# One block of 128 tokens is taken ahead of the other through an output projection, a normalization and the first expert scores

## The edit

Block 0 of the tokens goes through all four halves of `xo` first, is transposed, normalized and taken through head 0 of `pq` and its scores by itself, while block 1's part of the same work is put after it on the matrix engine and between the operations of block 0's list on VectorE. To let four halves of `xo` and the first half of `pq` be present at once, two of them are split into tiles of their own (`PARTS`: Br[4], Br[5] and Br[8], Br[9]) beside the three pairs of buffers `HL`. The first product of `pq` multiplies a weight tile's high part with high and low parts of the tokens in one matmul of 256 columns. The first list gives its 8 best experts to GpSimd as soon as they are known, the other 8 later. The second half of `pq` after the first is split behind this list instead of before it: `split_to(FIRST_PQ + 2)` on ScalarE, and the first `split_to(FIRST_PQ + 3 + h)` on VectorE, which takes two halves. In all lists the two lookups of indices are made in one operation each (`eq`, twice as wide). The final gain is fetched behind block 1's `scaled`.

```diff
-        eq = [Bf[1][:, 1024 + j * 256:1280 + j * 256].rearrange("p (k n) -> p k n", n=16) for j in range(2)]
+        eq = Bf[1][:, 1024:1536].rearrange("p (c k n) -> p c k n", c=2, n=16)
         si = Bf[1][:, 1760:1792].rearrange("p (c n) -> p c n", c=2)
         ei = Bf[1][:, 1824:1840]
         smx = Bf[1][:, 1856:1858]
-        rows = [Bf[j] for j in (6, 7, 8, 9, 10, 3, 4, 5)]
+        rows = [Bf[j] for j in (6, 10, 7, 3, 4, 5, 8, 9)]
 
         HG = pair(Bf[8])
...
 
-        norm = {key: (col(2), col(2), col(2)) for key in ("x", "mem", "h1", "h2", "x3", "x4")}
+        LAST_XO, FIRST_PQ = NUM["xo", 1, 1], NUM["pq", 0, 0]
+        PARTS, BEFORE, held_by = [], [], {}
+        for n in range(len(HALVES)):
+            spot = {LAST_XO: "a", FIRST_PQ: "b"}.get(n, (n if n < LAST_XO else n - 2) % NHL)
+            PARTS.append({"a": [Br[4], Br[5]], "b": [Br[8], Br[9]]}[spot] if spot in ("a", "b") else HL[spot])
+            BEFORE.append(held_by.get(spot))
+            held_by[spot] = n
+
+
...
             e.affine_select(out=cmask[64:128, :], in_=cmask[64:128, :], compare_op=ALU.is_ge, fill=0.0, base=0,
                             pattern=[[1, 64]], channel_multiplier=-1).then_inc(const.sem)
 
-            e.wait_ge(*inv["h2"])
+            e.wait_ge(*pe["XV", 3])
             for i in range(256):
                 h, tb, s = i // 32, i // 16 % 2, 16 * (i // 32) + i % 16
-                if i % 16 == 0:
+                if i == 0:
+                    e.wait_ge(*idx[0, 0, 0])
+                if i == 8 or i % 16 == 0 and i > 0:
                     e.wait_ge(*idx[h, tb])
+                if i == 2:
+                    e.wait_ge(*pe["xo", 1, 1])
+                if i == 6:
+                    e.wait_ge(*pe["pq", 0, 1])
                 if i >= NG:
                     e.wait_ge(*pe["ex", i - NG])
...
+            def t_block(name, k, h, tb, src, need=None):
+
+                n = NUM[name, k, h]
+                e.wait_ge(*lo[n])
+                w = [p[:, :].rearrange("p (k n) -> p k n", k=4) for p in PARTS[n]]
+                ps = bank((name, k, tb)) if h == 0 else ps_of((name, k, tb))
+                return prod(ps[:, :], lambda a, k: src[a][:, k, tb * 128:tb * 128 + 128],
+                            lambda b, k: w[b][:, k % 4, :], range(4 * h, 4 * h + 4), h == 0, h == 1, need)
+
+            def flip_block(key, name, k, tb):
+
+                ps = bank((key, tb, k))
+                e.wait_ge(*res[name, k, tb])
+                for kk in range(4):
+                    m = e.transpose(ps[:, kk * 128:kk * 128 + 128],
+                                    X[:, tb, (4 * k + kk) * 128:(4 * k + kk + 1) * 128], ident[:, :])
+                mark(m, (key, tb, k))
+
             def turn(key, j, src, dgs, need):
 
...
                     mark(m, ("XV", p))
-            for h in range(2):
-                t_half("xo", 0, h, oT, [lo_part["o", j] for j in range(4)])
-            t_half("xo", 1, 0, oT)
-            for j in range(2):
-                flip("h2T", j, "xo")
-            t_half("xo", 1, 1, oT)
-            for j in range(2, 4):
-                flip("h2T", j, "xo")
+
+            ot = [lo_part["o", j] for j in range(4)]
+            for k in range(2):
+                t_block("xo", k, 0, 0, oT, ot if k == 0 else None)
+                mark(t_block("xo", k, 1, 0, oT, ot if k == 0 else None), ("xo", k, 0))
+            flip_block("h2T", "xo", 0, 0)
+            mark(t_block("xo", 0, 0, 1, oT), ("used", 25))
+            flip_block("h2T", "xo", 1, 0)
+            mark(t_block("xo", 0, 1, 1, oT), ("xo", 0, 1))
+
+            def scores_block(tb):
+                ps = bank(("sc", 0, tb))
+                e.wait_ge(*(qhs if tb else qsum)[0])
+                for c in range(2):
+                    m = e.matmul(ps[:, c * 128:c * 128 + 128], qhT[:, c, tb * 128:tb * 128 + 128], skT[:, c, :],
+                                 start=True, stop=True)
+                mark(m, ("sc", 0, tb))
+
+            e.wait_ge(*lo[FIRST_PQ])
+            wq = [p[:, :].rearrange("p (k n) -> p k n", k=8) for p in PARTS[FIRST_PQ]]
+
+            ps = bank(("pq", 0, 0))
+            for c in range(2):
+                y = ps[:, c * 256:c * 256 + 256].rearrange("p (z t) -> p z t", z=2)
+                for k in range(8):
+                    if c == 0 and k % 4 == 0:
+                        e.wait_ge(*lo_part["h2", 0, k // 4])
+                    e.matmul(y, wq[0][:, k, c * 128:c * 128 + 128], XTT[:, :, k, 0:128], start=k == 0, stop=False)
+                    m = e.matmul(y[:, 0, :], wq[1][:, k, c * 128:c * 128 + 128], XT[0][:, k, 0:128], start=False,
+                                 stop=k == 7)
+            mark(m, ("pq", 0, 0))
+            e.wait_ge(*at["sk"])
+            scores_block(0)
+            mark(t_block("xo", 1, 0, 1, oT), ("used", 27))
+            mark(t_block("xo", 1, 1, 1, oT), ("xo", 1, 1))
+            for k in range(2):
+                flip_block("h2T", "xo", k, 1)
+            ps = bank(("pq", 0, 1))
+            for k in range(2):
+                e.wait_ge(*lo_part["h2", 1, k])
+            for c in range(2):
+                m = prod(ps[:, c * 128:c * 128 + 128], lambda a, k: wq[a][:, k, c * 128:c * 128 + 128],
+                         lambda b, k: XT[b][:, k, 128:256], range(8))
+            mark(m, ("pq", 0, 1))
+            scores_block(1)
 
 
             acc = [[bank(("acc", tb, h)) for h in range(2)] for tb in range(2)]
 
             def query(h):
...
-                if h == 0:
-                    e.wait_ge(*at["sk"])
                 for tb in range(2):
                     for c in range(2):
                         m = e.matmul(ps[:, (2 * tb + c) * 128:(2 * tb + c) * 128 + 128],
                                      qhT[:, c, tb * 128:tb * 128 + 128], skT[:, c, :], start=True, stop=True)
                 mark(m, ("sc", h))
 
-            query(0)
-            scores(0)
...
-                        e.wait_ge(*pe[USED[i - NHL]])
-                    e.activation(HL[i % NHL][0][:, :], ring[:, i % RING, :], ACT.Copy).then_inc(hi.sem)
+                    if BEFORE[i] is not None:
+                        e.wait_ge(*pe[USED[BEFORE[i]]])
+                    if i == LAST_XO:
+                        e.wait_ge(*pe["wo1", 1, 1])
+                    if i == FIRST_PQ:
+                        e.wait_ge(*pe["XT", 3])
+                    e.activation(PARTS[i][0][:, :], ring[:, i % RING, :], ACT.Copy).then_inc(hi.sem)
 
             def fetch(name, dst, src):
...
                 if h >= 3:
                     p = h - 3
                     part(("o", p), oT[0][:, 2 * p:2 * p + 2, :], half_ps(("XV", p)), pe["XV", p])
-            split_to(30)
-            for j in range(2):
-                gained("h2", j, "h2T", XT[0], 3)
-            for j in range(2, 4):
-                gained("h2", j, "h2T", XT[0], 3)
-
-            square("h2", X, res["xo", 1, 0])
-            sqrt("h2")
-            split_to(31)
+            split_to(FIRST_PQ)
+
+            def turned(tb, k):
+
+                e.wait_ge(*pe["h2T", tb, k])
+                ps = ps_of(("h2T", tb, k))
+                for kk in range(4):
+                    m = e.activation(XT[0][:, 4 * k + kk, tb * 128:tb * 128 + 128], ps[:, kk * 128:kk * 128 + 128],
+                                     ACT.Copy, scale=gains[:, 3, 4 * k + kk:4 * k + kk + 1])
+                m.then_inc(hi_part.sem)
+
+            def square_block(tb):
+                e.wait_ge(*res["xo", 1, tb])
+                e.activation(XG[:, tb, :], X[:, tb, :], ACT.Square, accum_out=norm["h2", tb][0]).then_inc(sqs.sem)
+
+            def scores_block(tb):
+                e.wait_ge(*inv["h2", tb])
+                e.wait_ge(*pe["sc", 0, tb])
+                e.activation(sc[0][:, tb, :, :], ps_of(("sc", 0, tb))[:, 0:256].rearrange("p (c n) -> p c n", c=2),
+                             ACT.Copy, scale=norm["h2", tb][0]).then_inc(scs.sem)
+
+            turned(0, 0)
+            square_block(0)
+            turned(0, 1)
+            sqrt(("h2", 0))
+            split_to(FIRST_PQ + 1)
+            scores_block(0)
+
+            turned(1, 0)
+            turned(1, 1)
+            square_block(1)
+            sqrt(("h2", 1))
 
             def queries(h):
...
-            queries(0)
-            e.wait_ge(*inv["h2"])
-            scores(0)
-            e.wait_ge(*xgs[0])
+            e.wait_ge(*pe["pq", 0, 1])
+            e.activation(qhT[:, :, 128:256], ps_of(("pq", 0, 1))[:, 0:256].rearrange("p (c t) -> p c t", c=2),
+                         ACT.Copy).then_inc(qhs.sem)
+            scores_block(1)
+            gates_exp(0, 0)
+            split_to(FIRST_PQ + 2)
+            e.wait_ge(*xgs[1])
             fetch("gfin", GB[:, :], A["gfin"].partition_broadcast(128))
-            gates_exp(0, 0)
             for h in range(8):
                 for tb in range(2):
...
                 if h >= 3:
                     p = h - 3
```

(235 more changed lines are left out.)

8 lines of the change are left out of this document (2 added, 6 removed).

## The computation

```python
h = h + o @ w_o                          # "xo": o is the cross-attention's result (256 x 1024)
xb = rmsnorm(h, g_ffn)                   # "h2"
# peer_ffn, for each of 2 blocks of 128 tokens and each of 8 heads
qh = xb @ w_pq                           # "pq": 256 columns for each head
s1 = qh[:128] . sub_keys1;  s2 = qh[128:] . sub_keys2          # "sc": 128 + 128 scores
v1, i1 = top_k(s1, 16);     v2, i2 = top_k(s2, 16)
cand = v1[:, None] + v2[None, :]         # 256 candidates
top_s, pos = top_k(cand, 16)
eidx = i1[pos // 16] * 128 + i2[pos % 16]                      # 16 of 16384 experts
g = softmax(top_s)
a = gelu(expert_down[eidx] . xb)
h += sum over the 16 of  g * a * expert_up[eidx]
```

## Baseline

| | |
|---|---|
| measured time | 1502.66 us (1494.79 to 1503.58, 3 runs) |
| the profiled execution | 1496.99 us, span 1495.2 us, granted clock 0.966 |
| busy share of the span | PE 86%, PEld 61%, DVE 63%, ACT 40%, POOL 19% |
| indirect loads of expert rows (queue q0) | 268.45 MB, 43.5% of the DMA engines' time |
| chain that ended last | PE 54%, DMA 22%, DVE 12%, ACT 8% |
| DVE L1675, low part of a half of weights | 118 times, mean 2291 ns |
| SP loads of halves (ring) | 117 times, 1024 KB each |
| ACT load of the final gain (GB<-in_gfin) | once, 512 KB |

### Its profile

How to read it: one execution, slowest core, us unless ns; L and a number is a source line. 1 busy time by engine, 2 the same in 40 slices (tenths; PEclk the granted TensorE clock), 3 DMA queues, 4 the chain that set the end, 5 groups by cost and what they waited for, 6 DMA issues and landing times.

```text
span 1495.2 us, 16428 instructions
## 1 busy us (share of the span) xinstructions
PE 1289.9 (86%) x6072; PEld 909.0 (61%) x6072; DVE 946.0 (63%) x1961; ACT 592.1 (40%) x1013; POOL 279.8 (19%) x281
## 2 busy tenths in 40 slices
PE   7998999287878888787878777699899999999998
PEld 7987797243424343342424223397488899999887
DVE  5656455687776868777677765564555456766445
ACT  4455453232322223132322221463445754545334
POOL 1000000244343535443434333000000000000000
PEclk9998899699999999999999999899899999999999
DMA  7442342499999999999999999355234445555551
GB/s 268 136 149 96 113 169 89 175 423 421 421 422 421 415 422 400 421 405 422 403 422 421 421 421 422 151 209 170 85 120 162 142 144 194 167 180 185 202 190 71
DMA packets 56982, 398.78 MB, mean 267 GB/s; under 512 B 7096, under 2 KB 7352, under 8 KB 9032
## 3 DMA queue, kind: packets, MB, share of 16 engines
q0 software_dynamic: 36864, 268.45, 43.5%
q1 hardware_dynamic: 17856, 125.84, 24.2%
q10 hardware_dynamic: 2184, 3.45, 0.7%
HBM read 396.67 MB, written 1.05 MB: 266 GB/s over the span
## 4 chain that ended last, share of the span: by engine, by line
PE 54%; DMA 22%; DVE 12%; ACT 8%; issue 4%; POOL 1%; ACTq 0%; SPq 0%; DVEq 0%; POOLq 0%
PE ps L727 41%; DMA B<-in_ex,eidx 21%; PE ps L970 9%; DVE B L2001 4%; ACT hl L1195 2%; DVE hl L1675 2%; ACT diags L1435 1%; ACT av_ L1430 1%; DVE XT L1684 1%; ACT L1576 1%; ACT L1430 1%; ACT L1417 1%; POOL B L691 1%; DVE av_ L2005 1%; PE ps L930 0%
## 5 line engine op out<-in xcount | busy, mean ns | idle before, releaser
L970 PE MATMUL ps<-B,diags 128*128 128x512 f32 x1024 | 480.4, 615 | 150.0 <-ACT diags L1435 150.0
L970 PEld LDWEIGHTS ps<-B,diags 128*128 128x128 f32 x1024 | 188.9, 193 | 431.3 <-ACT diags L1435 238.5
L1675 DVE TENSOR_TENSOR hl<-ring,hl 128x2048 fp32r<-128x2048 f32 x118 | 270.1, 2291 | 262.4 <-ACT hl L1195 262.2
L691 POOL DMA_INDIRECT B<-in_ex,eidx x256 | 273.7, 1069 | 648.6 <-PE ps L970 358.1
L2001 DVE CUSTOM_DVE_ANT_0 B<-B 128x1024 f32<-128x1024 f32 x256 | 309.8, 1220 | 111.3 <-DMA B<-in_ex,eidx 111.1
L1195 ACT ACTIVATE hl<-ring 128x2048 fp32r<-128x2048 f32 x118 | 224.8, 1908 | 136.4 <-PE ps L727 135.6
L727 PE MATMUL ps<-XT,hl 128*128 128x256 f32 x2136 | 268.4, 287 | 4.2 <-DVE XT L1684 4.2
L727 PEld LDWEIGHTS ps<-XT,hl 128*128 128x128 f32 x2136 | 262.1, 194 | 9.4 <-issue 5.1
L1430 ACT ACTIVATE av_<-av_ 128x2 f32<-128x2 f32 x128 | 26.0, 203 | 430.3 <-DVE av_ L2001 430.3
L727 PE MATMUL ps<-hl,R 128*128 128x512 f32 x792 | 182.7, 391 | 0.0
L727 PE MATMUL ps<-hl,XT 128*128 128x512 f32 (+1 forms) x720 | 164.3, 389 | 7.0 <-DVE B L2086 7.0
(11 more groups left out here) (312 smaller groups left out, 875.6 us busy)
## 6 DMA issues: line engine op xcount, KB each, us to landing
ring<-in_wt SPq DMA_DIRECT2D x117, 1024.0 KB, 4.9
B<-in_ex,eidx POOLq DMA_INDIRECT x256, 13.0
X<-in_x SPq DMA_DIRECT2D x2, 512.0 KB, 4.4
B<-in_mem ACTq DMA_DIRECT2D x1, 1024.0 KB, 10.3
ring<-in_wple SPq DMA_DIRECT2D x1, 1024.0 KB, 5.0
out<-B SPq DMA_DIRECT2D x4, 256.0 KB, 2.0
GB<-in_gffn ACTq DMA_DIRECT2D x1, 512.0 KB, 3.5
GB<-in_gfin ACTq DMA_DIRECT2D x1, 512.0 KB, 4.3
```

The lines of the kernel that those rows point to most:

```text
L691: e.indirect_dma_start(out=rows[i % NG][:, :], out_offset=None, in_=A["ex"], in_offset=bass.IndirectOffsetOnAxis(ap=eidx[:, tb, s:s + 1], ...
L970: m = e.matmul(acc[tb][hf][:, :], diags[:, i % 4, :], rows[i % NG][:, 1024 + 512 * hf:1536 + 512 * hf], start=(s == 0), stop=(s == 127))
L1675: e.tensor_tensor(w[1][:, :], ring[:, i % RING, :], w[0][:, :].bitcast(F32), ALU.subtract).then_inc(lo.sem)
```

## On the chip

Change in run time: -0.47%.

The changed kernel takes 1493.98 us (median of 20 runs, 1491.23 to 1498.70); the kernel before, run beside it, 1502.77 us (1494.15 to 1505.83). The two medians lie 8.8 us apart; single runs of the kernel before scatter over 12 us, so the gain is taken from the ratio of the two sets of runs. It is 0.9953, with a 95% interval of 0.9940 to 0.9966: 7.1 us faster, 5 to 9.

A forecast was written before the change was run, and what follows sets the result against it. The prediction took the DMA engines to bound the kernel from the first indirect load to about 942 us. A start 11 us earlier, less 3.7 us of bytes given back, nets 7 us: 1495 us, 1487 to 1502 in 8 of 10 cases.

The forecast's parts named there:

- the stream of the DMA engines as the bound: From the first indirect load to about 942 us: DMA engines full at 420 GB/s, so only an earlier start wins.
- summed 11 us: Start of the indirect loads: first load near 275.5 us instead of 286.35, 11 us earlier.
- Block 0's part of the output projection (`xo`): Before the first list: 48 matmuls at 0.227 us each, 10.9 us, ending at 250.5 us.
- the pieces up to the list: Transpositions to about 257 us, first pq to 261, then adding, scores and scaling some 2 us; list begins near 264.5.
- The insertions into the list: In block 0's first list: block 1's residual, 0.7 us, and two turns of about 1.3 us come in between.
- 3.7 us for 1.57 MB: In the stream: a half of weights (1.05 MB) and the final gain (0.52 MB) cost 3.7 us at 420 GB/s.
- The step that failed: Behind the first load: block 1's queries and the second half list end before the eight buffers have been filled.
- The gap: Refills behind the first eight buffers: longer VectorE and PE order holds them up, eating the 11 us; 1506 us.

## Review

### Why the prediction came out near the measured time, and which step failed

**The main cause.** The stage of the 256 indirect loads of expert rows, from the first issue to the wait for the last row, keeps the DMA engines busy for 664 us (share 1.00, 413 GB/s on average), and the change issues the first of these loads at 273.26 instead of 286.35 us. With everything else of the change kept and only the first load held to 286.21 us, the kernel took 1501.35 us, 0.13% more than the kernel before beside it (interval 0.01% less to 0.26% more). So the gain is the earlier start of that stream, less what the stream gives back: in the traces 13.1 us less 7.6, the last row 5.5 us sooner, and by the ratio of the times 7.1 us (5 to 9).

**What bounds the kernel.** The prediction took the stream of the DMA engines as the bound, which only an earlier start can move. The run with the start put back bears this out: there the wider index lookups and fewer operations of VectorE in all sixteen lists were kept, and the stage was 2.1 us longer than before, where the 1.05 MB of weights that fell into it take 2.5 us at 417 GB/s. They brought nothing by themselves that can be seen.

**How much sooner.** The prediction summed 11 us, to a first load near 275.5 us. Measured are 13.1, at 273.26. Block 0's part of the output projection (`xo`) took what had been summed (48 matmuls in 10.94 us, forecast 10.9), but it began at 238.28 where the trace of before has 239.58 us, and the pieces up to the list took 24.0 us where 24.9 had been summed; the list started at 262.30 us, forecast 264.5. The 1.3 us of earlier begin lie within the scatter and are counted here as luck: the profiles of the changed kernel and its four variants, with the same code up to there, begin `xo` anywhere from 237.7 to 239.8 us. The insertions into the list (the residual 0.69 us, two splits of 1.12 us) cost what was expected or a little less.

**What is given back as bytes.** The prediction charged 3.7 us for 1.57 MB that fall into the stream now, a half of weights (1.05 MB) and the final gain, a vector of the last normalization (0.52 MB). With the first load held until the whole first list was there, these bytes lay in the stream and no stretch of it ran low; the stage took 3.5 us more than before (659.5 against 656.0). With the start put back, the final gain was fetched ahead of the stream, 1.05 MB were left in it, and the stage was 2.1 us longer than before. With the final gain loaded three more times, 1.57 MB on top, the stage grew by 4.55 us, 3.85 without what a stretch that ran low lost in addition. That is 2.0 to 2.5 us for each MB; the term was of the right size.

**The step that failed.** The prediction said that block 1's queries and the second half of the list would end before the eight row buffers had been filled, and put nothing into its sum for refills that come late. The premise held: the queries ended at 281.8 us, the list at 280.0, and the eighth load was issued at 283.26. (Ahead of the seventh GpSimd stood idle for 1.3 us until the queries, whose weights lie in its buffer, had ended; the DMA engines had a share of 1.02 meanwhile, at 280 to 283 us.) What it was to show did not hold. Behind the queries ScalarE still had the copy, the scores, the exponentials and a half of weights to do before the first gelu at 288.81 us, so the first matmul on a row came 16.7 us after the first load, where it had come 11.5 us after it before the change, and the stream fell to 328 GB/s between 306 and 318 us. The gap had been named as the way to a loss of 11 us, by the longer order of work on VectorE and the matrix engine, and stood with nothing in the sum; it cost 4.3 us of transport, and ScalarE's order was a part of it that had not been counted. With ScalarE's order altered alone, so that the exponentials come ahead of its wait for the queries and the half of weights behind the first rows, the first matmul on a row came at 285.97 instead of 289.97 us (0.6 of it from an earlier start), that stretch rose to 416 GB/s, and the lost transport fell to 1.4 us; the kernel took 1490.43 us, which by time alone is not set apart from 1493.98. With the first load held for the whole list (282.34 us) the stretches that ran low were full and the stage was 4.1 us shorter: more than half of the 7.6 us that the split list won at the start was lost again at the refills.

The trace has a second cause of that wait, which no run tried by itself. Block 1's queries took 10.49 us at a granted clock of 0.50, and ScalarE stood idle for 8.0 us until they ended. At the 0.125 us of each of the 48 matmuls of the query product before, at 1.00, they would take 6.0 us, so some 4.5 us of the wait may be the clock's, by this estimate.

Between the queries and the first gelu ScalarE switches its function tables twice. The Trainium skill, "ScalarE activation tables: per-element evaluation and per-set limits", section "What a function is on this engine", puts two functions of different sets one table load of 1283 ns apart; by the rows here, 1.25 us of the load ahead of the exponentials and 1.28 us of the one ahead of the gelu lie on the chain that ended last, and the trace agrees.

The forecast of 1495 us was met at 1493.98 us because 2.1 us more at the start, 1.3 of them luck, stood against 4.3 us of a gap that had been left out. In the traces the end of the stage moved by 5.5 us where the sum of the forecast's terms gives 7.3, and the interval of the measured gain, 5 to 9 us, holds both: the size came out better than the steps behind it.

### What to carry to other kernels

When a long stretch is bound by a stream of loads into a ring of buffers, an earlier first load is worth its full time only if the first buffer is freed earlier by as much (here the first load came 13.1 us earlier, the first matmul on a row 7.9, the end of the stage 5.5): count the time from the first load to the first refill, before and after, engine by engine, and look at what each engine's fixed order puts ahead of the first consumer. Work that is moved out of the way of the start lands in the stage behind it, as bytes (3.85 us for 1.57 MB here) or as a place in some engine's order. The rate of the DMA engines in short windows behind the start shows the gap at once (328 GB/s at 306 to 318 us), where the average over the stage (413 against 416 GB/s) hardly does.

### What the hardware showed beside this

Bytes of another queue lengthened the stream by what they weigh: three loads of 0.52 MB from SyncE made the stage of the loads that GpSimd issues 4.55 us longer, 3.85 of it the bytes' own at 1.57 MB. The Trainium skill, "DMA: Bandwidth & Descriptors", section "Issuing engines are not separate DMA queues", says that transfers issued from the scalar, sync or gpsimd engine run on the same 16 DMA engines and interleave; the run agrees.

The matrix engine's clock nearly doubled the price of a matmul in block 1's queries. Block 0's `pq`, 16 matmuls of 256 and 16 of 128 columns, took 3.66 us (0.114 us each) at a granted clock of 1.00; block 1's, 48 matmuls of 128 columns and as many columns in all, took 10.49 us (0.219 us each) at 0.50, which is the level of 1.2 GHz. Ahead of it the engine had stood idle for 3.3 us, waiting for VectorE's low part. Before the change 48 matmuls of 256 columns, twice as many columns, took 5.99 us (0.125 us each) at 1.00. At these sizes the number of matmuls and the clock set most of the time, and the columns little of it. The windows:

```profile
255.00:270.00 15.00, 11.50 (x71) 9.82 (x69) 11.53 (x41) 5.83 (x14) 0.00 (x0) 1.00 0.21 70
270.00:274.00 4.00, 2.72 (x13) 2.75 (x14) 3.63 (x12) 0.42 (x3) 0.74 (x1) 0.50 0.02 4
```
